# Two-column-piece chunks behind a sum, sums without waits, and gates ahead of values in a two-block network

## The chip, the cores and the metric

The kernel runs on one core of one Trainium2 chip (trn2). The metric is the time of one execution on the device, in microseconds (us). One further execution was recorded by the hardware profiler; all rows shown below come from that one.

## The reference, cut to what matters

The input has 256 tokens of width 2048; 16 learned tokens are put in front for the first block, so that has 272. All arithmetic is float32.

```python
def first_block(x, ...):                       # 272 tokens
    h = concat([meta, x])
    for layer in range(2):
        hn = rms_norm(h, norm_mix[layer])
        h = h + (mla_mixer(hn) if layer == 0 else rglru_mixer(hn))    # attention, then a linear recurrence
        h = h + swiglu(rms_norm(h, norm_ffn[layer]), ffn_w_gu[layer], ffn_w_down[layer])
    return rms_norm(h, norm_final)[:, 16:]

def second_block(x, ...):                      # 256 tokens
    for layer in range(2):
        proj = rms_norm_2(x, norm_gain[layer]) @ w_in[layer]          # queries, keys, values, gates, 8 forget columns
        # four mixers of 8 heads x 64: dilated, stick-breaking, block-selected, forgetting attention
        y = stack([o_a, o_b, o_c, o_d]) * silu(gate)
        x = x + y @ w_out[layer]
```

In the stick-breaking mixer the scores of a query row are needed only for keys to its left, so key rows 0 to 127 meet 256 query columns and key rows 128 to 255 meet 128.

## The kernel before

**Arithmetic.** Every large product is float32 in three passes on TensorE. A weight tile is split into a rounded high part (ScalarE, `hi`, written to `w_hi`) and a remainder (VectorE, `lo`, written to `w_lo`), the activations likewise (`x_hi`, `x_lo`; `hid_hi`, `hid_lo` in the feed-forward), and each 128 x 128 tile gives the matmuls high x high, high x low, low x high. `use_slot` issues them (L665): for each chunk `k` of 128 rows, for two output halves `outs`, three matmuls. Normally the weights are the stationary operand and the activations, one column a token, move (256 or 272 columns). With `moving_weights` the roles are exchanged; the values of the second block are made so, with 256 weight columns moving (264 in unit 0, where the 8 forget columns ride along, `VF`, `VF_SLOTS`).

**Slots and turns.** SP's queue loads weight slots (8 chunks x 256 columns, 1 MB; 11 chunks in the down products) into the four buffers of `raw`; the split parts have two buffers. Slot `n` is read by TensorE after waits on `lo_half` (first half) and `lo_made` (all of it), and it frees its buffers through `slot_half` and `slot_done`. A `turn` is four slots: 512 output columns, in two pairs `x` of PSUM banks, each pair the sum of two slots (chunks 0 to 7 and 8 to 15). The order of slots before is pair 0, pair 1, pair 0, pair 1. `behind[i]` runs other TensorE work after slot `i`, and a pair may be begun when `pair_free` says that its last result was read.

**Stages with 256 columns**, in order of time: the LRU output product (`LWO`, 1294 to 1392 us), the second feed-forward (`ffn(1, ...)`, 1392 to 2129 us: up products in turns of gate and up columns, down products in slots of 11 chunks), and the second block (two layers, to the end). The stages before have 272 columns.

**Sums.** The squares for a norm are summed over the partitions by one matmul with a matrix of ones, in `sum_squares` (L705). It stands behind the second slot of the next product, whose inputs are not yet divided by the norm; the division is done where results are read. With 256 tokens `sum_squares` ends in a wait for its own result (`ss_made`). There are four such places: in the second feed-forward, two in unit 0 of layer 0, one in unit 0 of layer 1.

**Units of the second block.** A layer has eight units of four heads, two units a mixer (units 2 and 3 are stick-breaking, 6 and 7 forgetting), and then the output product. A unit has two turns on TensorE: queries and keys (192 matmuls), then values and gates (192). In between and behind stand: `turn_probs2(u-1)`, the transposes of the unit before's probabilities (L997), or for a stick unit its products with triangular tables (L988 to L991), ahead of the second turn; `values2(u-1)` (L1006, L1007) and `head_squares(u)` (L1014) behind its first slot; in unit 1 `sum_forget` (L1051 to L1056) behind its second slot; and `scores2(u)` (L963 to L976) after the turn. Before, the second turn has values in pair 0 and gates in pair 1: values first half, gates first half, values second half, gates second half. ScalarE copies the values out (`values_gates`, L1598), VectorE multiplies the gates by the norm (L2322), ScalarE takes their silu.

The activations of the second block are in the tile `x_all`, the first four chunks of the output product's in `head_hl`; the output product's first turn is written out by hand in `late_half` (L1094).

Of the kernel before, what the change touches and what calls it, by code (L numbers as in the profile page):

```python
# [46 lines left out]
HD = 64  # L47
# [84 lines left out]
def build(nc, xT, vecs, tables, wf, mla_w_in, mla_w_uq, mla_w_ukv, mla_w_o, lru_w_in, lru_y_gates,  # L132
# [3 lines left out]
    with ExitStack() as ctx:  # L136
# [347 lines left out]
        VF_SLOTS = (B2.n + 4, B2.n + 6)  # L484
# [10 lines left out]
        def _(sp):  # L495
# [101 lines left out]
            def unit_slots(layer, u, part):  # L597
                for i in range(4):
                    c0, k0 = MIX * (2 * part + i % 2) + 256 * u, KD * layer + 8 * (i // 2)
                    n, src = B2.n + 4 * part + i, w2[:, k0:k0 + 8, c0:c0 + 256]  # L600
                    if u == 0 and n in VF_SLOTS:
                        sp.wait_ge(lo_made, n - RAW + 1 + 4 * LT * layer)
                        wide = slot_view(raw, n % RAW, 8, VF)
                        sp.dma_start(wide[:, :, 256:VF], wf2[:, k0:k0 + 8, :]).then_inc(wf_in[i // 2], 16)
# [36 lines left out]
        def _(pe):  # L641
            def use_slot(n, rn, kn, width, k0, a_hi, a_lo, outs, first, last, moving_weights=False, at_chunk=None,
                         more=None, ahead=None):

                hi, lo = slot_view(w_hi, n % 2, kn, width), slot_view(w_lo, n % 2, kn, width)
                half = 4 if kn == 11 else kn // 2
                for k in range(kn):
                    if k == 0 and n == 0:
                        pe.wait_ge(quarter_lo, 1)
                    elif k == 0:  # L650
                        pe.wait_ge(lo_half, n + 1 + 4 * rn)
                    if k == 2 and n == 0:
                        pe.wait_ge(lo_half, 1)
                    if k == half:
                        mm.then_inc(slot_half, 1)
                        pe.wait_ge(lo_made, n + 1 + 4 * rn)
                    if at_chunk is not None:
                        at_chunk(k0 + k)
                    x_of = (a_hi[:, k0 + k, :], a_lo[:, k0 + k, :])
                    if ahead is not None and k0 + k < 4:  # L660
                        x_of = (ahead[:, 0, k, :], ahead[:, 1, k, :])
                    for out, c in outs:
                        for i, (w, x) in enumerate(((hi, x_of[0]), (hi, x_of[1]), (lo, x_of[0]))):
                            l, r = (x[:, c], w[:, k, :]) if moving_weights else (w[:, k, c], x)
                            mm = pe.matmul(out, l, r, start=first and k == 0 and i == 0,  # L665
                                           stop=last and k == kn - 1 and i == 2)
                if more:
                    mm = more()
                mm.then_inc(slot_done, 1)
# [8 lines left out]
            def turn(place, rn, rp, kn, a_hi, a_lo, tokens, at_chunk=None, behind=None, values=False,  # L678
                     more=None, ahead=None, value_cols=256, in_last=None):

                for i in range(4):
                    x, last = i % 2, i >= 2
                    if not last:
                        pair_wait(x, place.p[x] + rp)
                    moving = values and x == 0
                    use_slot(place.n + i, rn, kn, value_cols if moving else 256, kn * last, a_hi, a_lo,
                             [(bank(2 * x + m, value_cols if moving else tokens), slice(P * m, P * m + P)) for m in range(2)],
                             not last, last, moving, at_chunk if x == 0 else in_last if last else None,
                             (more or {}).get(i), ahead)
                    if behind and i in behind:  # L690
                        behind[i]()

            def turns(place, count, kn, a_hi, a_lo, tokens, at_chunk=None, behind=None, add=0):

                turn(place, add, add, kn, a_hi, a_lo, tokens, at_chunk, behind)
                with pe.Fori(1, count) as r:
                    turn(place, r + add, r + add, kn, a_hi, a_lo, tokens)

            def sum_squares(nm, blocks, tokens, b=4, of=acc):
# [6 lines left out]
                if tokens == SEQ:  # L706
                    pe.wait_ge(ss_made, nm.n0 + 1)
# [177 lines left out]
            def ffn(f, nm, tokens):  # L885
                for half in range(2):
                    turns(up_place(f, half), FT, 8, packed(x_hi, tokens), packed(x_lo, tokens), tokens,
                          normed(nm) if half == 0 else None,
                          {1: lambda: sum_squares(nm, 8, tokens)} if half == 0 else None)
# [40 lines left out]
            for half in range(2):  # L930
                for i in range(4):
                    if half == 0:
                        if i < 2:
                            pair_wait(i, LWO.p[i])
                        else:
# [3 lines left out]
                             half == 0, half == 1, at_chunk=split_pairs(0) if i == 0 else None)  # L939
# [6 lines left out]
            for layer in range(2):  # L946
                def scores2(u):
# [86 lines left out]
                for u in range(UNITS):  # L1034
# [79 lines left out]
        def _(act):  # L1114
            def hi(n, rn, width, wider=False, between=None):
# [3 lines left out]
                if n >= 2:  # L1119
                    act.wait_ge(slot_done if wider or n == VF_SLOTS[0] else slot_half, n - 1 + 4 * rn)  # L1120
# [389 lines left out]
            for layer in range(2):  # L1510
# [30 lines left out]

                def stick_rounding(u):
                    if unit_kind(u)[0] == 1:
# [14 lines left out]
                for u in range(UNITS):  # L1558
# [19 lines left out]
                    def head_rsqrt():  # L1578
                        if u == 1:
                            act.wait_ge(f_chain, 3 + 3 * layer)  # L1580
                            act.activation(lf[:, 1, :], lf[:, 1, :], ACT.Exp, scale=-1.0).then_inc(f_act, 1)
                            act.wait_ge(f_act, 1 + 2 * layer)
                            act.activation(lf[:, 1, :], lf[:, 1, :], ACT.Ln, bias=1.0).then_inc(f_act, 1)
# [6 lines left out]
                    def values_gates(x):  # L1590
                        act.wait_ge(slot_done, n + 4 + x + 3 + 4 * rl)
                        if x == 0:
                            if u == 0:
                                act.wait_ge(r_tok_made, 1 + layer)
                                act.activation(lf[:, 0, :].rearrange("p (a b) -> p a b", a=2), ps[:, 0:2, 256:VF],
                                               ACT.Copy).then_inc(f_out, 1)
                            for tt in range(2):
                                c = act.activation(v2[:, tt, :], ps[:, tt, 0:256], ACT.Copy, scale=r_tok[:, tt, 0:1])  # L1598
                            c.then_inc(pair_free[0], 1)
# [3 lines left out]
                        else:  # L1603
                            act.wait_ge(pair_free[1], B2.p[1] + 2 * u + 2 + rl)
                            act.activation(g2[:], g2[:], ACT.Silu).then_inc(gate_made, 1)
# [5 lines left out]
                    turn(after(B2, 2 * u + 1), rl, W8, values_gates, W8, before_last=behind_norm)  # L1611
# [26 lines left out]
        def _(dve):  # L1638
# [515 lines left out]
            for layer in range(2):  # L2154
# [88 lines left out]
                for u in range(UNITS):  # L2243
# [12 lines left out]
                    for i in range(4, 6):  # L2256
# [7 lines left out]
                        lo(n + i, rl, W8)  # L2264
                    if u > 0:
                        turned(u - 1)
# [11 lines left out]
                    if u == 1:  # L2278
                        dve.wait_ge(f_act, 2 + 2 * layer)
                        for c in (0, HD):  # L2280
                            dve.tensor_tensor(lf_wide[:, :, c:c + 8], lf[:, 2, :].rearrange("p (a b) -> p a b", a=2),
                                              lf[:, 1, :].rearrange("p (a b) -> p a b", a=2), ALU.add)
                        dve.tensor_tensor(lf[:, 2, :], lf[:, 2, :], lf[:, 1, :], ALU.add).then_inc(f_ready, 1)
# [24 lines left out]
                    if u == 1:  # L2308
# [6 lines left out]
                                          ALU.subtract).then_inc(rows_made, 1)  # L2315
                    lo(n + 8, rl, W8)
# [3 lines left out]
                    if u == 0:  # L2320
                        dve.wait_ge(rstd_made, R_MADE[layer])
                    dve.tensor_tensor(g2[:], ps[:, 2:4, 0:SEQ], rms(SEQ), ALU.mult).then_inc(pair_free[1], 1)  # L2322
# [6 lines left out]
                    if u < UNITS - 1:  # L2329
                        lo(n + 9, rl, W8)  # L2330
                    if u == 0:
# [71 lines left out]
```

## Time and profile before

| | |
|---|---|
| runs (3) | 3099.99, 3102.19, 3102.22 us; median 3102.19 |
| profiled execution | 3128.11 us; span of its trace 3126.3 us |
| TensorE matmuls | 25,968, as many weight loads |
| moved by DMA | 551 MB, 176 GB/s on average |

PE is TensorE's matmul row and PEld its weight loads, DVE VectorE, ACT ScalarE, SPq the queue of SP that issues the weight transfers. The span is from the first to the last instruction. A matmul's duration in the trace is from its start to its modelled end; matmuls overlap, so the rate of a stream is its time divided by its matmuls, not that duration.

### The profile page before, as it was taken

How to read it: one execution, taken by the hardware profiler on the slowest of the kernel's cores; microseconds unless marked ns; L12 is line 12 of the kernel's file. 1: busy time of each engine (PE TensorE's matmuls, PEld its weight loads, DVE VectorE, ACT ScalarE, POOL GpSimd, SP SyncE). 2: the span in 40 equal slices, each digit the busy share in tenths (PEclk: the TensorE clock that was granted, in tenths of full speed). 3: DMA queues.
4: the chain of work that ended last, by engine and by line, in shares of the span. 5: the costliest groups of instructions: out<-in, count | busy, mean ns of one | idle time of the engine just before them, and what ended most of it. 6: DMA issues, size and time to landing. Idle time of an engine off the chain costs nothing.

```text
span 3126.3 us, 60496 instructions
## 1 busy us (share of the span) xinstructions
PE 3115.1 (100%) x25968; PEld 3085.1 (99%) x25968; DVE 1857.9 (59%) x2028; ACT 1604.5 (51%) x2085; POOL 0.2 (0%) x4
## 2 busy tenths in 40 slices
PE   9999999999999999999999999999999999999999
PEld 9999999999999999999999999999999999999999
DVE  7655555445555477765554455557667666766664
ACT  7654444334343366754443344446556665656663
POOL 0000000000000000000000000000000000000000
PEclk9999999999999999999999999999999999999999
DMA  7335555645556555565566455656656556656554
GB/s 239 117 122 179 179 180 179 192 154 175 178 179 195 160 176 179 176 197 183 183 213 188 162 185 183 209 175 170 172 171 174 166 171 191 177 169 176 169 162 148
DMA packets 530944, 551.10 MB, mean 176 GB/s; under 512 B 15472, under 2 KB 524528, under 8 KB 529648
## 3 DMA queue, kind: packets, MB, share of 16 engines
q1 hardware_dynamic: 530800, 549.00, 56.3%
q8 instruction: 112, 1.84, 0.2%
q14 instruction: 32, 0.26, 0.0%
HBM read 541.56 MB, written 2.10 MB: 174 GB/s over the span
## 4 chain that ended last, share of the span: by engine, by line
PE 96%; ACT 1%; DVE 1%; DMA 0%; issue 0%; SPq 0%; ACTq 0%; DVEq 0%
PE ps L665 88%; PE ps L737 2%; PE ps L1094 1%; PE ps L1006 1%; PE ps L805 1%; PE ps L997 1%; PE ps L1014 0%; PE ps L973 0%; PE ps L913 0%; PE ps L836 0%; PE ps L810 0%; ACT w_hi L1122 0%; DMA raw<-mla_w_in_dram 0%; PE ps L969 0%; PE ps L846 0%
## 5 line engine op out<-in xcount | busy, mean ns | idle before, releaser
L665 PE MATMUL ps<-x_all,w_hi 128*128 128x256 f32 (+1 forms) x11680 | 2091.7, 282 | 5.0 <-DVE x_all L1775 1.8
L665 PEld LDWEIGHTS ps<-x_all,w_hi 128*128 128x128 f32 x11680 | 1794.1, 188 | 14.4 <-issue 5.4
L665 PE MATMUL ps<-x_all,w_lo 128*128 128x256 f32 (+1 forms) x5840 | 1646.5, 282 | 0.0
L665 PEld LDWEIGHTS ps<-x_all,w_lo 128*128 128x128 f32 x5840 | 1105.1, 189 | 0.0
L1648 DVE TENSOR_TENSOR w_lo<-raw,w_hi 128x1024 fp32r<-128x1024 f32 (+3 forms) x496 | 650.8, 1313 | 560.8 <-ACT w_hi L1129 559.6
L1129 ACT ACTIVATE w_hi<-raw 128x1024 fp32r<-128x1024 f32 (+3 forms) x496 | 559.9, 1131 | 689.9 <-PE ps L665 669.8
L1642 DVE TENSOR_TENSOR w_lo<-raw,w_hi 128x1024 fp32r<-128x1024 f32 (+2 forms) x496 | 595.0, 1201 | 483.3 <-ACT w_hi L1122 480.7
L1122 ACT ACTIVATE w_hi<-raw 128x1024 fp32r<-128x1024 f32 (+2 forms) x496 | 513.2, 1036 | 374.5 <-PE ps L665 371.7
L665 PE MATMUL ps<-hid_hi,w_lo 128*128 128x272 f32 (+1 forms) x1408 | 400.9, 285 | 0.0
L665 PE MATMUL ps<-hid_hi,w_hi 128*128 128x272 f32 (+1 forms) x1408 | 400.5, 284 | 0.0
L665 PE MATMUL ps<-hid_lo,w_hi 128*128 128x272 f32 (+1 forms) x1408 | 400.0, 284 | 0.0
L665 PEld LDWEIGHTS ps<-hid_hi,w_lo 128*128 128x128 f32 x1408 | 267.5, 190 | 0.0
L665 PEld LDWEIGHTS ps<-hid_lo,w_hi 128*128 128x128 f32 x1408 | 265.1, 188 | 0.0
L665 PEld LDWEIGHTS ps<-hid_hi,w_hi 128*128 128x128 f32 x1408 | 264.5, 188 | 0.0
L665 PE MATMUL ps<-w_hi,x_all 128*128 128x256 f32 (+1 forms) x1024 | 182.1, 280 | 0.0
L665 PEld LDWEIGHTS ps<-w_hi,x_all 128*128 128x128 f32 x1024 | 156.2, 188 | 0.0
L665 PE MATMUL ps<-w_lo,x_all 128*128 128x256 f32 (+1 forms) x512 | 142.8, 279 | 0.0
L665 PEld LDWEIGHTS ps<-w_lo,x_all 128*128 128x128 f32 x512 | 96.0, 188 | 0.0
L1382 ACT ACTIVATE hid_hi<-gated 128x544 f32 (+3 forms) x44 | 28.4, 646 | 127.5 <-DVE gated L1944 127.5
L1379 ACT ACTIVATE sil<-sil 128x544 f32<-128x544 f32 (+1 forms) x44 | 28.4, 646 | 84.6 <-DVE sil L1936 84.6
L1195 ACT ACTIVATE sq<-h 128x512 f32<-128x512 f32 (+3 forms) x40 | 25.8, 644 | 78.1 <-DVE h L1724 70.5
L737 PE MATMUL ps<-c_hi,w_hi 128*128 128x272 f32 x224 | 65.3, 291 | 0.1
(290 smaller groups left out, 2120.1 us busy)
## 6 DMA issues: line engine op xcount, KB each, us to landing
raw<-ffn_w_gu_dram SPq DMA_DIRECT2D x176, 1024.0 KB, 5.0
raw<-w_in_dram SPq DMA_DIRECT2D x128, 1024.0 KB, 5.5
raw<-ffn_w_down_dram SPq DMA_DIRECT2D x64, 1408.0 KB, 6.5
raw<-w_out_dram SPq DMA_DIRECT2D x32, 1024.0 KB, 5.4
raw<-lru_w_in_dram SPq DMA_DIRECT2D x24, 1024.0 KB, 5.5
raw<-mla_w_o_dram SPq DMA_DIRECT2D x16, 1024.0 KB, 5.3
raw<-lru_w_o_dram SPq DMA_DIRECT2D x16, 1024.0 KB, 5.3
raw<-lru_y_gates_dram SPq DMA_DIRECT2D x8, 1280.0 KB, 5.5
```

What stands on the lines that cost most here:

```text
L665: mm = pe.matmul(out, l, r, start=first and k == 0 and i == 0, stop=last and k == kn - 1 and i == 2)
L737: mm = pe.matmul(out, wt[:, k, at:at + P], x[:, k, :], start=first and k == rows[0] and i == 0, stop=last and k == rows[-1] and i == 2)
L805: return pe.matmul(out(x, i), qn[:, x, q0:q0 + P], kn[:, x, 0:keys], start=start, stop=not start)
L997: mm = pe.transpose(ps[:, 4 + hd, a:a + P], s2[:, hd, a:a + P], tb("ident"))
L1006: pe.matmul(out, v2[:, 0, vh], p2[:, hd, 0:256], start=True, stop=False)
L1094: mm = pe.matmul(bank(2 * x + m, SEQ), w[:, k - 8, P * m:P * m + P], a[:, k, :], start=False, stop=k == KD - 1 and i == 2)
L1122: e = act.activation(h_part, r, ACT.Copy)
L1129: e = act.activation(h_part, r, ACT.Copy)
L1379: act.activation(sil[:, :, 0:tokens], sil[:, :, 0:tokens], ACT.Silu).then_inc(sil_made, 1)
L1382: act.activation(packed(hid_hi, tokens)[:, bass.ds(2 * r, 2), :], gated[:, :, 0:tokens], ACT.Copy).then_inc(hidhi_made, 1)
L1642: e = dve.tensor_tensor(l_part, r, h_part.bitcast(F32), ALU.subtract)
L1648: e = dve.tensor_tensor(l_part, r, h_part.bitcast(F32), ALU.subtract)
```

## The change

1. `sum_squares` no longer waits for its own result.
2. `use_slot` gets `in_halves`: for the chunks named there each matmul is issued as two of 128 moving columns with the same weights. It is used for chunk 8 of the first turn of the second feed-forward (the first chunk behind its sum) and for chunk 12 of the first slot of the second half in the LRU output product.
3. The second turn of a unit has the gates in pair 0 and the values in pair 1, one after the other: gates first half, gates second half, values first half, values second half. SP loads in that order, and the wide slots of unit 0 are the last two. ScalarE and VectorE read the results in that order; the silu comes ahead of the values' copies.
4. The forget sums of unit 1 stand behind the first slot, ahead of `head_squares`; the logarithms and additions that they need are issued earlier on ScalarE and VectorE.
5. In the stick scores the 128-column matmul comes ahead of the 256-column one.

```diff
-        VF_SLOTS = (B2.n + 4, B2.n + 6)
+        VF_SLOTS = (B2.n + 6, B2.n + 7)
...
                 for i in range(4):
-                    c0, k0 = MIX * (2 * part + i % 2) + 256 * u, KD * layer + 8 * (i // 2)
+                    column, half = (3 - i // 2, i % 2) if part else (i % 2, i // 2)
+                    c0, k0 = MIX * column + 256 * u, KD * layer + 8 * half
...
                             l, r = (x[:, c], w[:, k, :]) if moving_weights else (w[:, k, c], x)
+                            if k0 + k in in_halves:
+                                for at in (slice(0, P), slice(P, 2 * P)):
+                                    mm = pe.matmul(out[:, at], l, r[:, at], start=False, stop=False)
+                                continue
...
-                    x, last = i % 2, i >= 2
+                    x, last = (i // 2, i % 2 == 1) if values else (i % 2, i >= 2)
...
-                    moving = values and x == 0
+                    moving = values and x == 1
...
-                if tokens == SEQ:
-                    pe.wait_ge(ss_made, nm.n0 + 1)
...
                           {1: lambda: sum_squares(nm, 8, tokens)} if half == 0 else None,
+                          in_halves=(8,) if half == 0 and tokens == SEQ else ())
...
                             half == 0, half == 1, at_chunk=split_pairs(0) if i == 0 else None,
+                             in_halves=(12,) if half == 1 and i == 0 else ())
...
                         if m == 1:
-                            pe.matmul(ps[:, 4 + hd, 0:256], k[:, 0:P], q, start=True, stop=True)
-                            mm = pe.matmul(ps[:, 4 + hd, 256:384], k[:, P:256], q[:, P:256], start=True, stop=True)
+                            pe.matmul(ps[:, 4 + hd, 256:384], k[:, P:256], q[:, P:256], start=True, stop=True)
+                            mm = pe.matmul(ps[:, 4 + hd, 0:256], k[:, 0:P], q, start=True, stop=True)
...
+                        if u == 1:
+                            sum_forget()
                         head_squares(u)
                     behind = {0: behind_first}
-                    if u == 1:
-                        behind[1] = sum_forget
...
-                    act.wait_ge(slot_done if wider or n == VF_SLOTS[0] else slot_half, n - 1 + 4 * rn)
+                    act.wait_ge(slot_done if wider or n in VF_SLOTS else slot_half, n - 1 + 4 * rn)
...
+                    dve.wait_ge(slot_done, n + 6 + 4 * rl)
+                    if u == 0:
+                        dve.wait_ge(rstd_made, R_MADE[layer])
+                    if u > 0:
+                        dve.wait_ge(y_made, u + UNITS * layer)
+                    dve.tensor_tensor(g2[:], ps[:, 0:2, 0:SEQ], rms(SEQ), ALU.mult).then_inc(pair_free[0], 1)
                     lo(n + 8, rl, W8)
-                    dve.wait_ge(slot_done, n + 4 + 1 + 3 + 4 * rl)
...
-                    dve.tensor_tensor(g2[:], ps[:, 2:4, 0:SEQ], rms(SEQ), ALU.mult).then_inc(pair_free[1], 1)
```

## Rows read from the trace of the kernel before

**Rows 1.** The page: busy us of the engines, granted clock, chain by engine.
```profile
PE 3115.1 (100%) x25968; PEld 3085.1 (99%) x25968; DVE 1857.9 (59%) x2028; ACT 1604.5 (51%) x2085; POOL 0.2 (0%) x4
...
PEclk9999999999999999999999999999999999999999
...
PE 96%; ACT 1%; DVE 1%; DMA 0%; issue 0%; SPq 0%; ACTq 0%; DVEq 0%
```

**Rows 2.** Windows, L665 alone: window, its us, busy us (matmuls), clock, DMA.
```profile
1320.20:1393.74 73.54, 73.54 (x648) 73.50 (x648) 1.00 0.63 200
1394.39:2140.74 746.35, 746.35 (x6336) 746.30 (x6336) 1.00 0.58 186
```

**Rows 3.** Groups by form, same stretches: count, busy us, mean ns of one.
```profile
L665 PE MATMUL ps<-x_all,w_hi 128*128 128x256 f32 x432 | 73.6, 276 | 0.5 <-DVE x_all L1696 0.5
...
L665 PE MATMUL ps<-x_all,w_hi 128*128 128x256 f32 x2816 | 497.7, 281 | 0.1
...
L665 PE MATMUL ps<-hid_lo,w_hi 128*128 128x256 f32 x704 | 197.8, 281 | 0.0
```

**Rows 4.** Chain in the second block: start us, us, what.
```profile
2179.97 22.81 PE ps L665 x192
...
2212.37 5.66 PE ps L665 x48
...
2281.72 21.98 PE ps L665 x192
...
2382.26 21.99 PE ps L665 x192
...
2708.67 5.45 PE ps L665 x48
...
2979.54 22.82 PE ps L665 x192
```

**Rows 5.** Groups by form in unit 2's second turn, one short window for each slot.
```profile
L665 PE MATMUL ps<-w_hi,x_all 128*128 128x256 f32 x30 | 5.3, 279 | 0.0
...
L665 PE MATMUL ps<-x_all,w_hi 128*128 128x256 f32 x30 | 5.3, 276 | 0.0
...
L665 PE MATMUL ps<-w_hi,x_all 128*128 128x256 f32 x28 | 4.8, 276 | 0.0
...
L665 PE MATMUL ps<-x_all,w_hi 128*128 128x256 f32 x28 | 5.0, 281 | 0.0
```

**Rows 6.** Waits, whole span: engine waiting, for whom, us in total, times, longest.
```profile
PEld ps L665 <- PE ps L705: 1.8, 4, 0.5
```

**Rows 7.** Timeline of the weight loads around two sums (start us, us).
```profile
319.33 0.31 PEld L705 LDWEIGHTS ps<-acc,ones 128*128 128x128 f32 x2
319.69 0.42 PEld L665 LDWEIGHTS ps<-x_all,w_hi 128*128 128x128 f32 x2
320.05 0.19 PEld L665 LDWEIGHTS ps<-x_all,w_lo 128*128 128x128 f32 x1
...
1393.63 0.30 PEld L705 LDWEIGHTS ps<-acc,ones 128*128 128x128 f32 x2
1394.39 0.30 PEld L665 LDWEIGHTS ps<-x_all,w_hi 128*128 128x128 f32 x2 [0.46 <-PE ps L705]
1394.62 0.19 PEld L665 LDWEIGHTS ps<-x_all,w_lo 128*128 128x128 f32 x1
```

**Rows 8.** Chain, matmuls of 128 moving columns in the second block.
```profile
2202.78 1.31 PE ps L997 x12
...
2353.71 0.06 PE ps L989
2353.77 0.11 PE ps L990
```

**Rows 9.** Groups by form behind layer 0's last transposes (2552.8 to 2554.6 us).
```profile
L1094 PE MATMUL ps<-x_all,w_lo 128*128 128x256 f32 x6 | 1.7, 276 | 0.0
```

**Rows 10.** Waits and ScalarE's groups, whole span; SPq from the queue's own waits.
```profile
SPq L499 <- DVE w_lo L1648: 2620.3, 472, 11.7
...
DVE g L2322 <- PE ps L665: 29.7, 14, 3.3
...
ACT w_hi L1122 <- DMA raw<-mla_w_in_dram: 1.8, 2, 1.2
...
L1605 ACT ACT_TABLE_LOAD x16 | 20.5, 1283 | 0.3
...
L1598 ACT ACTIVATE v<-ps,r_tok 128x256 f32<-128x256 f32 x32 | 13.1, 462 | 0.0
```

More of the change, by code:

```diff
@@ L603, in unit_slots @@
                         wide = slot_view(raw, n % RAW, 8, VF)
-                        sp.dma_start(wide[:, :, 256:VF], wf2[:, k0:k0 + 8, :]).then_inc(wf_in[i // 2], 16)
+                        sp.dma_start(wide[:, :, 256:VF], wf2[:, k0:k0 + 8, :]).then_inc(wf_in[half], 16)
                         sp.dma_start(wide[:, :, 0:256], src).then_inc(landed[n % RAW], 16)
@@ L642, in use_slot @@
             def use_slot(n, rn, kn, width, k0, a_hi, a_lo, outs, first, last, moving_weights=False, at_chunk=None,
-                         more=None, ahead=None):
+                         more=None, ahead=None, in_halves=()):
                 hi, lo = slot_view(w_hi, n % 2, kn, width), slot_view(w_lo, n % 2, kn, width)
@@ L688, in turn, with turns @@
                              not last, last, moving, at_chunk if x == 0 else in_last if last else None,
-                             (more or {}).get(i), ahead)
+                             (more or {}).get(i), ahead, in_halves if i == 2 else ())
                     if behind and i in behind:
                         behind[i]()
-            def turns(place, count, kn, a_hi, a_lo, tokens, at_chunk=None, behind=None, add=0):
-                turn(place, add, add, kn, a_hi, a_lo, tokens, at_chunk, behind)
+            def turns(place, count, kn, a_hi, a_lo, tokens, at_chunk=None, behind=None, add=0, in_halves=()):
+                turn(place, add, add, kn, a_hi, a_lo, tokens, at_chunk, behind, in_halves=in_halves)
                 with pe.Fori(1, count) as r:
@@ L888, in ffn @@
                           normed(nm) if half == 0 else None,
-                          {1: lambda: sum_squares(nm, 8, tokens)} if half == 0 else None)
+                          {1: lambda: sum_squares(nm, 8, tokens)} if half == 0 else None,
+                          in_halves=(8,) if half == 0 and tokens == SEQ else ())
                     def hidden(k):
@@ L938, in _ @@
                              [(bank(2 * i + m, SEQ), slice(P * m, P * m + P)) for m in range(2)],
-                             half == 0, half == 1, at_chunk=split_pairs(0) if i == 0 else None)
+                             half == 0, half == 1, at_chunk=split_pairs(0) if i == 0 else None,
+                             in_halves=(12,) if half == 1 and i == 0 else ())
             with pe.Fori(2, 4) as r:
@@ L1540, in exps2, with forget_logs @@
                     e.then_inc(s_exp, 1)
+                def forget_logs():
+                    act.wait_ge(f_chain, 3 + 3 * layer)
+                    act.activation(lf[:, 1, :], lf[:, 1, :], ACT.Exp, scale=-1.0).then_inc(f_act, 1)
+                    act.wait_ge(f_act, 1 + 2 * layer)
+                    act.activation(lf[:, 1, :], lf[:, 1, :], ACT.Ln, bias=1.0).then_inc(f_act, 1)
                 def stick_rounding(u):
+                    if u == 0:
+                        forget_logs()
                     if unit_kind(u)[0] == 1:
@@ L1610, in behind_norm @@
                             split_ahead(yT, head_hl)
-                    turn(after(B2, 2 * u + 1), rl, W8, values_gates, W8, before_last=behind_norm)
+                    turn(after(B2, 2 * u + 1), rl, W8, gates_values, W8, before_last=behind_norm)
                 out_place = after(B2, 2 * UNITS)
@@ L2264, in _ @@
                         lo(n + i, rl, W8)
+                    if u == 1:
+                        dve.wait_ge(f_act, 2 + 2 * layer)
+                        for c in (0, HD):
+                            dve.tensor_tensor(lf_wide[:, :, c:c + 8], lf[:, 2, :].rearrange("p (a b) -> p a b", a=2),
+                                              lf[:, 1, :].rearrange("p (a b) -> p a b", a=2), ALU.add)
+                        dve.tensor_tensor(lf[:, 2, :], lf[:, 2, :], lf[:, 1, :], ALU.add).then_inc(f_ready, 1)
                     if u > 0:
@@ L2277, in _ @@
                         dve.tensor_copy(r_tok[:].rearrange("p a b -> p (a b)"), ps[:, 4, 32:48]).then_inc(r_tok_made, 1)
[L2278 to L2283, printed above, removed]
                     if is_normed:
```

33 lines of the change are left out of this document (13 added, 20 removed).

## The prediction

> **What bounds the kernel.** I read the page's busy shares first [rows 1]. TensorE's matmuls and its weight loads fill the span (100% and 99%), one load for every matmul; VectorE works 59% of the time and ScalarE 51%. The granted clock is full (2.4 GHz) in every slice, and the chain is 96% TensorE. So only two things can move the end: what TensorE is given to do, and the rate at which it does it. A wait on another engine costs only where it reaches TensorE.
>
> Then I looked at the rate, in the windows of the matmul line [rows 2]. Two stretches of the same form (128 stationary columns, 256 moving columns): in the LRU output product 648 take 73.54 us, 113.5 ns each; in the second feed-forward 6,336 take 746.35 us, 117.8 ns each. Clock and busy share are the same, and the engine waits for nothing in either. I call these the quick and the slow pace. They can be told apart by the mean duration of one matmul too, 276 and 281 ns [rows 3]; the down products, which read other tiles, have 281 ns as well, so the slow pace lasts through all 6,336.
>
> The chain in the second block shows what sets a pace [rows 4]. Of the 14 query and key streams of 192 matmuls, seven take 22.81 or 22.82 us and seven 21.98 or 21.99 us, with the same work and tiles. The pace is settled behind an interruption and then kept: the same 48 gates of unit 1 take 5.66 us in layer 0 and 5.45 in layer 1. All four streams behind stick scores are quick, of ten behind other scores three. Unit 2 shows how it passes between the parts of a turn [rows 5]: values first half slow (279 ns), then, behind other matmuls, gates first half quick (276), values second half quick (276), gates second half slow (281). So a step from gates to values keeps the pace and a step from values to gates turns it round. Five units in each layer have this pattern.
>
> **The change, part by part.**
>
> *Second feed-forward.* The sum of squares stands between the quick stretch and the slow one. Behind it the kernel now waits for its own sum, and 4 of the 4 such places leave the weight loads idle, 1.8 us together [rows 6]. The change takes the wait away and puts twelve 128-column matmuls in place of the first six of chunk 8. What is settled there holds for some 6,330 matmuls: 6,330 x (117.8 - 113.5) = 27.2 us if it comes out quick, nothing if slow. The trace has no 256-column sum without a wait and no such pieces in a stream. The nearest row for the pieces is the output product behind twelve 128-column transposes: there each matmul comes after one weight load, the loads set the rate, and the stream behind it (weights stationary, activations moving, as here) runs at 276 ns, the quick pace [rows 8, 9]. I therefore take quick, -27.2 us, and keep 0 as the other end.
>
> The Trainium skill speaks against this: its page "TensorE: Matmul & The Clock Gate" (section "Step-by-step: what each phase is for") says that the moving operand and the weight load have separate read ports, so that loading the next weights takes nothing from the running matmul. By that, nothing about the order of loads and matmuls could set a pace, and this term would be 0. The trace, with 113.5 and 117.8 ns for the same form [rows 2], agrees with that page only if something else sets the pace.
>
> *No waits behind sums* (four of them: second feed-forward, two in layer 0, one in layer 1). With the wait, 0.99 us pass from the sum's first weight load to the third load of the stream behind it (1393.63 to 1394.62); the 272-column sum, which has no wait, needs 0.72 us (319.33 to 320.05) [rows 7]. That is 0.27 us, a little more because 256 columns are shorter: I take 0.3 x 4 = -1.2 us, between 0 and the 1.8 us of [rows 6]. The two streams of unit 0 behind such sums can change pace too (94 x 4.3 ns = 0.4 us each layer): left at 0.
>
> *Pieces, two places* (chunk 8 of the feed-forward, chunk 12 in the LRU output product). Each piece has its own weight load. Twelve transposes of 128 columns take 1.31 us, 109 ns each; a single 128-column matmul whose weights were loaded ahead takes 0.06 us, the next 0.11 [rows 8]. So twelve pieces cost between 12 x 0.06 = 0.7 and 1.3 us, in place of 6 x 0.1135 = 0.7: 0 to +0.6 us a place. I take the upper end, since every piece needs a load: +1.3 us in all. In the LRU output product the stream is quick already; should the pieces turn it, 640 x 4.3 ns = +2.8 us, in the range only.
>
> *Gates in front of values.* The order in the second turn of a unit becomes gates, gates, values, values, with the probabilities' transposes ahead of the first and the values product of the unit before between first and second. The first gates now follow the transposes, where the late half of the output product was quick [rows 9] and the values of before slow: 48 x 4.3 ns = 0.2 us. The last three have only steps that keep the pace (gates to gates, gates to values), so the slow last 48 of ten units become quick: another 0.2 us. Together 10 x 0.42 = -4.2 us; the four other units I leave at 0. Ends: -5.9 (all 14) to +4.9 us (every stream slow).
>
> *Narrow stick scores first.* Same eight matmuls a unit, order turned, so the last is 256 wide, as in the other scores. Behind those, seven of ten streams are slow [rows 4]. I take slow for the four streams that are quick now: 4 x 0.83 = +3.3 us; the other end is 0. The ten behind other scores can flip either way (7 x -0.83 to 3 x +0.83); left at 0.
>
> *Moved at no price, and under which cover.* VectorE reads the gates of a unit after the second slot instead of the fourth; today it sits waiting for TensorE there, 29.7 us in 14 waits [rows 10], so the read comes earlier and the weight splits queued behind it are not held. ScalarE's values copies (462 ns each, two) now come behind the last slot of the turn; the next user of that bank pair is the second slot of the next unit, a score block and 48 matmuls (5.4 us at the least) later. Without that cover it would be some 2 us a unit. The forget logarithms move ahead of a weight split on ScalarE and can delay it by two activations and their table loads (1.28 us each) [rows 10]; splits run a slot and a half ahead, about 8 us. The weight transfers of a turn come in another order with the same sizes; SP's queue spends 2,620 us waiting for free slots, and ScalarE waited for a weight transfer only in the first product [rows 10], so the wide slots' new place hides.
>
> **Sum.** -27.2 - 1.2 + 1.3 - 4.2 + 3.3 = -28.0 us. The profiled execution took 3128.1 us (span 3126.3 and 1.8 us around it); 28.0 less is 3100.1. The median of the runs is 3102.2, 25.9 us less than the profiled one, and I set the difference against it: 3102.2 - 28.0 = 3074.2 us.
>
> **Rivals.** 0.2% of the time (6.2 us) is about what can be told from no change.
>
> 1. *No flip where it counts.* Either the pieces leave the feed-forward slow, or the runs without a profile have it quick already: what the profiled execution takes more than the median (25.9 us) is close to the 27.2 us of the slow pace there, and nothing else in the trace is idle for so long. For: 4 of 4 sums with a wait ended slow, and no row shows the pieces. Against: the wait is for TensorE's own sum, so there is little that a profile could shift. Time: 3102.2 - 1.2 + 1.3 - 4.2 + 3.3 = 3101 us, no measurable change. The page of the Trainium skill named above leads here too, with the same sum.
> 2. *Half a flip.* The up products (4,224) go quick, the down products read other tiles and fall back: 2,112 x 4.3 ns = 9.1 us less gain, 3083 us. For: in unit 2 a change of tiles' roles turned the pace. Against: the slow pace passed into the down products and back unchanged [rows 3].
> 3. *Slower.* The runs have the feed-forward quick today and the pieces settle it slow. The place is chunk 9 of the first up product, the price 27.2 us on top of rival 1, 3128 us; it decides as soon as some 1,440 of the 6,330 matmuls (6.2 us) run slow that were quick. For: the 25.9 us again, and of streams behind other interruptions many are slow. Against: the transposes' rows [rows 8, 9].
>
> **Chances.** Forecast 0.46, half a flip 0.08, no flip 0.30, slower 0.16. Forecast and half a flip are faster by over 0.2%, and 0.01 of the no-flip case with lucky streams in the second block: faster 0.55; same 0.29; slower 0.16. The forecast's own range is 3066 to 3083 (second-block streams some 8 us either way, waits and pieces 2 us). To leave out no more than 2 in 10 the range goes to the no-flip case with its unknowns, 3104; the slower case is left out. Predicted: 3074 us, 3066 to 3104.
>
> **What would show it.** In the profile after, the window over the second feed-forward should hold 6,330 matmuls in about 718 to 720 us at 276 ns; 746 us there is rival 1, a mix of 276 for the up and 281 for the down products is rival 2. The idle weight loads behind sums should be gone. Twelve 128-column matmuls should stand at two places with 1.3 us each. A unit's second turn should show 48 gates at 5.45 us and then 144 matmuls at 16.3 us; query and key streams behind stick scores 22.8 us. The prediction is wrong if the pace behind the pieces is slow, or if the profile gains 28 us and the runs do not.

## The result, and the profile after

The changed kernel takes 3090.81 us (median of 19 runs, 3089.80 to 3092.99). That is 11.4 us (0.37%) less than the 3102.19 us that the prediction started from. I had forecast 28.2 less, 3074 us. The result lies in the range but far from the point.

Timed beside it, the kernel before showed something that its three first runs had not: over 19 runs, those three among them, its median is 3127.19 us, in two groups, 9 runs from 3099.99 to 3103.14 and 10 from 3127.19 to 3130.94, with nothing in between. The ratio over all of them is 0.9919 [0.9897, 0.9941], and it hangs on how many fell into either group: the changed kernel is 11.1 us under the median of the 9 (3101.92) and 39.0 under that of the 10 (3129.79). The three runs given first happened to lie in the lower group, the profiled execution (3128.11) in the upper one. The changed kernel has one group.

The page of the changed kernel: busy us of the engines, granted clock, chain by engine.

```profile
PE 3077.4 (100%) x25980; PEld 3047.4 (99%) x25980; DVE 1856.9 (60%) x2028; ACT 1603.5 (52%) x2085; POOL 0.2 (0%) x4
...
PEclk9999999999999999999999999999999999999999
...
PE 96%; ACT 1%; DVE 1%; DMA 0%; issue 0%; SPq 0%; ACTq 0%; DVEq 0%
```

TensorE is as full as before [rows 1] and has 12 matmuls more (24 pieces for 12 matmuls); it needs 37.7 us less for them, at the same full clock (2.4 GHz). So the rate changed, not the work. The windows of the main matmul line, in the LRU output product and the second feed-forward (window, its us, busy us with matmuls and loads, clock, DMA):

```profile
1321.40:1394.15 72.75, 72.75 (x642) 72.75 (x642) 1.00 0.62 201
1396.00:2112.90 716.90, 716.90 (x6326) 716.90 (x6327) 1.00 0.60 193
```

Both now run at 113.3 ns a matmul, where the second had 117.8 [rows 2]. The groups by form of that second window say the same of the up and the down products:

```profile
L670 PE MATMUL ps<-x_all,w_hi 128*128 128x256 f32 x2810 | 477.9, 276 | 0.0
...
L670 PE MATMUL ps<-hid_lo,w_hi 128*128 128x256 f32 x704 | 194.3, 276 | 0.0
```

276 ns, the quick pace's mean, in place of the 281 of [rows 3]. The chain shows the two places of the pieces and a unit of the second block (start us, us, what):

```profile
1320.04 1.53 PE ps L668 x12
1321.56 72.84 PE ps L670 x642
1394.40 0.43 PE ps L710 x2
1394.83 1.29 PE ps L668 x12
...
2226.28 1.31 PE ps L1002 x12
2227.59 5.46 PE ps L670 x48
...
2252.70 21.98 PE ps L670 x192
2276.97 5.65 PE ps L670 x48
2284.17 16.55 PE ps L670 x144
2302.33 21.97 PE ps L670 x192
```

All 14 query and key streams now take 21.97 or 21.98 us, those behind stick scores too (2302.33, say); in [rows 4] seven took 22.81 or 22.82. The 48 gates behind transposes are quick (5.46), those behind stick products, four in all, slow (5.65). The 144 matmuls behind them are quick in each unit from the second on.

### The profile page after: what moved, and what is told of

The parts are those of the page before. It is cut to its first block, busy times and chain, and to the rows that moved or that the text cites. A ratio compares the mean times of both kernels' runs of the same rounds, so it can differ in the third digit from the quotient of the medians.

```text
span 3088.7 us, 60516 instructions
## 1 busy us (share of the span) xinstructions
PE 3077.4 (100%) x25980; PEld 3047.4 (99%) x25980; DVE 1856.9 (60%) x2028; ACT 1603.5 (52%) x2085; POOL 0.2 (0%) x4
## 4 chain that ended last, share of the span: by engine, by line
PE 96%; ACT 1%; DVE 1%; DMA 0%; issue 0%; SPq 0%; ACTq 0%; DVEq 0%
PE ps L670 88%; PE ps L740 2%; PE ps L1099 1%; PE ps L1011 1%; PE ps L808 1%; PE ps L1002 1%; PE ps L1019 0%; PE ps L978 0%; PE ps L917 0%; PE ps L839 0%; PE ps L813 0%; ACT w_hi L1127 0%; DMA raw<-mla_w_in_dram 0%; PE ps L974 0%; PE ps L849 0%
## 5 line engine op out<-in xcount | busy, mean ns | idle before, releaser
L670 PE MATMUL ps<-x_all,w_hi 128*128 128x256 f32 (+1 forms) x11672 | 2065.8, 281 | 3.8 <-DVE w_lo L1650 1.3
```

## The experiments

I call the two groups of runs of the kernel before "lower" (3098.5 to 3103.1 us in all that follows) and "upper" (3126.5 to 3130.9).

**The kernel before again** (no edit).

> The kernel before, unchanged. Theory A (the wait behind the sum leaves the pace of the second feed-forward to chance): its times fall into two groups some 27 us apart, near 3102 and 3129 us, with few in between, and in the profile the second feed-forward is at 276 ns a matmul where the execution takes about 3102 us and at 281 ns where it takes about 3129 us; all other stages last the same as in the profile of before within 1 us. Rival B (something outside the second feed-forward makes the groups): a 3102 us profile has it at 281 ns and another stage shorter by 27 us.

Six runs: 3101.7 and 3101.8, the others 3126.6 to 3127.8. Two groups again, so the three first runs were no fair sample. The profiled one took 3127.81. A later profile of the same kernel took 3101.35:

> The kernel before once more, for its profile alone. By theory A about four of ten executions are of the 3102 us group; in such a one the stretch between the second feed-forward's sum and the sum of unit 0 is 719 us with matmuls of 276 ns, in the other group 747 us with 281 ns, and all else within 1 us of the profile of before.

Windows of the matmul line over output product and feed-forward, first of the 3127.81 us execution, then of the 3101.35 us one:

```profile
1320.30:1393.84 73.54, 73.54 (x648) 73.50 (x648) 1.00 0.62 201
1394.49:2141.10 746.61, 746.51 (x6336) 746.30 (x6336) 1.00 0.58 186
```

```profile
1320.05:1396.44 76.39, 76.39 (x648) 76.35 (x648) 1.00 0.60 193
1397.09:2115.60 718.51, 718.38 (x6336) 718.18 (x6336) 1.00 0.60 193
```

One kernel, two executions, and each of the two stretches has the other's pace: 73.54 and 746.61 us against 76.39 and 718.51. The 28.1 us of the feed-forward less the 2.85 of the product are 25.3 of the 26.5 us between the two executions. Most of the rest is in the second block, where six query and key streams are slow in the first and five in the second ([rows 4] had seven). The profiler does not cause it: profiled executions are found in either group, as are runs without a profile. Nor does the chip alone: on one chip all 17 runs of the kernel before (and the profiled 3101.35) were in the lower group, and in a later series on that chip 2 of 9. So the runs do not look like independent draws; something that lasts through a series seems to bear on the group, and no run here shows what. In all, 43 of 74 timed runs are in the lower group. Each group splits again by 1 to 3 us (11 runs up to 3100.0, 32 from 3100.9; 24 up to 3128.2, 7 from 3129.0). That is about what the output product's pace is worth, and the three profiles fit it, but it is not shown for the other runs.

**No waits behind sums, nothing else.**

```diff
-                if tokens == SEQ:
-                    pe.wait_ge(ss_made, nm.n0 + 1)
```

> The kernel before without the waits behind the four sums, nothing else. Theory A with the pieces as the cause: without wait and without pieces the stream behind the sum is slow every time, as behind the wait-free sums of unit 0 in the profile of the changed kernel (117.8 ns), so all runs in one group near 3128 us. Rival C (taking the wait away is enough, the pieces do nothing): all runs near 3101 us. Rival D (nothing settles the pace): two groups as in the kernel before.

3127.06 us (4 runs, 3126.13 to 3127.80), all in the upper group, on a chip where 4 of 11 runs of before were in the lower one. The profile's window over the feed-forward, and the weight loads around its sum:

```profile
1394.19:2140.60 746.41, 746.41 (x6336) 746.36 (x6336) 1.00 0.58 186
```

```profile
1393.83 0.30 PEld L705 LDWEIGHTS ps<-acc,ones 128*128 128x128 f32 x2
1394.16 0.41 PEld L665 LDWEIGHTS ps<-x_all,w_hi 128*128 128x128 f32 x2
1394.50 0.19 PEld L665 LDWEIGHTS ps<-x_all,w_lo 128*128 128x128 f32 x1
```

From the sum's load to the third load behind it 0.67 us pass, 0.99 with the wait [rows 7]: 0.32 us saved, as forecast. The pace is not helped. Four runs of one group could be chance, with 7 of 11 runs of before in it; the midway pair below adds four more whose stream is slow behind this sum.

**The feed-forward parts alone** (no waits, pieces at both places; the second block as before), and **the pieces behind the feed-forward's sum alone** (waits kept).

> The kernel before without waits and with both sets of pieces; the second block as before. Theory A: one group of runs near 3101 us (3102 less 1.2 for waits, 1.3 more for the pieces), second feed-forward at 276 ns. Rival D: two groups. Theory on the second block: its two layers last 497 and 488 us as before, since nothing there is changed but the waits.

> The kernel before with the twelve pieces at chunk 8 of the second feed-forward and nothing else; the sums keep their waits. Theory (the pieces alone settle the quick pace, whatever interrupts TensorE ahead of them): feed-forward quick in every run (about 719 to 720 us), one group at 3100 to 3104 us. Rival (the pieces are right only where the sum has no wait): two groups as in the kernel before, 3100 to 3104 and 3126 to 3130 us, or one near 3128 us.

3100.45 us (3099.64 to 3100.77) and 3100.12 us (3099.85 to 3101.70), four runs each, all in the lower group, while 7 of 11 runs of before on the first chip and 3 of 11 on the second were in the upper one. The feed-forward's window in the second kernel:

```profile
1394.92:2112.40 717.48, 717.48 (x6330) 717.42 (x6330) 1.00 0.60 193
```

Quick, with the wait or without it. Four lower runs alone could be chance here too, with 8 of 11 runs of before in that group. What follows the other sums of this same execution, shown below, excludes it: the pieces do it alone.

**The second block's parts alone** (waits kept, no pieces).

> The kernel before with the second block's changes alone (gates ahead of values, forget sums earlier, narrow stick scores first); waits kept, no pieces. Theory A: two groups again, each some 9 to 10 us shorter than those of the kernel before, near 3092 and 3119 us; the second block's 14 query and key streams all at 22.0 us. Rival E (the second block's gain needs what the pieces do before it): query and key streams as before, seven at 22.8 us, and a gain of 4 us at most.

3091.44, 3092.83, 3117.06 and 3117.06 us: two groups, the lower one some 10 us under the lower runs of before on that chip (3102.3 to 3102.8), the upper one as far under the upper (3126.5 to 3127.9). In its profile all 14 query and key streams are quick, with no piece ahead of them. So the second block's parts give some 10 us, where I had -0.9 for gates and stick scores together, and they do not choose the feed-forward's pace.

**Stick scores wide first again** (the rest as changed).

```diff
-                            pe.matmul(ps[:, 4 + hd, 256:384], k[:, P:256], q[:, P:256], start=True, stop=True)
-                            mm = pe.matmul(ps[:, 4 + hd, 0:256], k[:, 0:P], q, start=True, stop=True)
+                            pe.matmul(ps[:, 4 + hd, 0:256], k[:, 0:P], q, start=True, stop=True)
+                            mm = pe.matmul(ps[:, 4 + hd, 256:384], k[:, P:256], q[:, P:256], start=True, stop=True)
```

> The changed kernel with the stick scores in their old order (256 columns first). If the narrow-first order keeps the pace: the four query and key streams behind stick scores go to 22.8 us and the time rises by 3.3 us, to 3094. If the pace comes from the stream ahead of the scores (now quick values, before gates) and is carried through them: no change, 3091 us. In the kernel before, the query and key stream was slow behind quick last gates and quick behind slow last gates at all twelve scores without forget terms; if the gates' form, not the stick scores' order, does that, the first outcome is not needed.

3094.29 us (3093.24 to 3096.31, 10 runs), about 3.5 more than the change. In its chain the stream behind a unit's stick scores stands beside one behind other scores:

```profile
2204.99 21.98 PE ps L670 x192
...
2303.79 22.81 PE ps L670 x192
```

The four streams behind stick scores are slow, the ten others quick: 4 x 0.83 = 3.3 us. So narrow-first keeps the quick pace here, worth what I had booked as its cost.

**Without the pieces in the output product**, and **one pair in place of twelve pieces** (only the chunk's first matmul is cut; the edit shown is this one's), both the rest as changed.

```diff
-                            if k0 + k in in_halves:
+                            if k0 + k in in_halves and i == 0 and c.start == 0:
```

> The changed kernel without the pieces in the LRU output product; those behind the second feed-forward's sum stay. If the stall ahead of chunk 12 settles the pace there by itself (quick in each profile so far): 0.6 us less, 3090 us, one group. If the stall leaves it to chance: some runs 2.3 us longer (642 matmuls at the slow pace less 0.6). If the second feed-forward's pace depends on it: runs near 3118 us.

> The changed kernel with only the first of the six matmuls of each named chunk in two pieces, so 2 pieces in place of 12 at both places. If any piece behind the sum settles the pace: the second feed-forward at 276 ns in every run and 1.0 us less for ten pieces fewer at two places, 3090 us. If it takes the row of pieces: slow or by chance, some or all runs near 3118 us.

3090.21 us (6 runs: four from 3089.7 to 3090.2, two at 3092.0 and 3093.0) and 3089.40 us (5 runs, 3088.86 to 3091.76). Without the pieces two runs lie some 2.4 us above the others. The output product's pace would fit by the arithmetic, but this is not shown: no profile caught such a run, and single runs as far above the rest are found with the pieces in place too (3092.99 of the changed kernel, 3091.76 of the pair). One pair does what twelve pieces do. In the chain it takes 0.41 us and 0.17 us at the two places, the twelve 1.53 and 1.29:

```profile
1320.30 0.41 PE ps L668 x2
...
1394.53 0.17 PE ps L668 x2
```

**The pieces in the output product alone** (waits kept). From the profiles so far I had come to think that a sum with a wait turns the pace round: quick product, slow feed-forward, or the reverse.

> The kernel before with the twelve pieces at chunk 12 of the LRU output product and nothing else; the sums keep their waits. Theory (pieces settle the quick pace; a sum with a wait turns the pace round): the output product is quick in every run (about 74 us behind its chunk 12), so the second feed-forward is slow in every run (about 747 us), one group of runs at 3126 to 3129 us, where the kernel before has two groups. Rival (what settles the feed-forward is chance at its own sum, whatever came before): two groups again, 3100 to 3104 and 3126 to 3130 us, with the output product quick in both.

3098.79, 3099.31, 3099.58 and 3127.98 us: two groups. The chain of the 3099.31 us execution, and its windows:

```profile
1319.51 1.52 PE ps L667 x12
1321.03 72.84 PE ps L669 x642
1393.87 0.45 PE ps L709 x2
```

```profile
1320.87:1393.71 72.84, 72.84 (x642) 72.80 (x642) 1.00 0.62 200
1394.36:2112.50 718.14, 718.14 (x6336) 718.14 (x6336) 1.00 0.61 193
```

Product quick, sum with its wait, feed-forward quick. My theory of the turn is refuted: the pace ahead of the sum does not decide the one behind it. I then compared what follows the other sums with a wait. Chains around the sum of layer 1, in the 3127.81 us and the 3101.35 us execution of the kernel before:

```profile
2638.26 0.45 PE ps L705 x2
2638.75 17.41 PE ps L665 x144
```

```profile
2612.20 0.45 PE ps L705 x2
2612.69 17.05 PE ps L665 x144
```

Where the feed-forward was slow this stream is slow too (17.41 us, of which 96 matmuls have 256 columns), where it was quick this is quick (17.05). It is the same at the four sums of each profile of a kernel that has the waits and no pieces behind them: all four slow in three profiles, all four quick in two. The sixth profile with waits is that of the pieces behind the feed-forward's sum alone. Its sum of layer 1 is followed by a slow stream, and so are both sums of unit 0 in layer 0:

```profile
2610.22 0.45 PE ps L709 x2
2610.71 17.41 PE ps L669 x144
```

This execution was a slow one, then, and behind the pieces, after the same wait, its feed-forward is quick all the same. So the pace behind a sum with a wait is no toss at each sum. It goes with the execution.

**What a pair does.** A pair put into the middle of a slow stream (no waits, no other pieces; third slot of the first up turn of the feed-forward's second half), and a second pair at that place in the kernel with one pair at either place, where the stream is quick. The lines that place the first:

```diff
-                          {1: lambda: sum_squares(nm, 8, tokens)} if half == 0 else None)
+                          {1: lambda: sum_squares(nm, 8, tokens)} if half == 0 else None,
+                          in_halves=(8,) if half == 1 and tokens == SEQ else ())
```

> The kernel before without the waits behind sums, and one pair of 128-column pieces not behind the sum but in the middle of the feed-forward, at the third slot of the first turn of its second half (up products, about 372 us behind the sum), in a stream that nothing interrupts there. Theory A (a pair sets the quick pace wherever it stands): the first half of the feed-forward stays slow as in the run without the waits (about 3,168 matmuls at 117.8 ns), the second half is quick: 27.2 / 2 = 13.6 us less than that kernel's 3127.1, 3113 to 3114 us. Theory B (only what follows an interruption can settle a pace): the pair changes nothing, 3126 to 3128 us.

> The changed kernel with one pair of pieces at either place, and one pair more at the third slot of the first turn of the feed-forward's second half, where the stream is quick already. Theory A (a pair sets the quick pace): the stream stays quick, 719 us for the feed-forward, 3089.4 us as with the two pairs alone, within 0.5. Rival (a pair turns a pace round, and stood only ahead of streams that were slow): the second half goes slow, 13.6 us more, 3103 us. Theory B gives 3089.4 us too.

3113.04 us (3112.64 to 3113.77) and 3089.23 us (3088.46 to 3090.41), four runs each. The windows before and behind the midway pair, first in the slow stream, then in the quick one:

```profile
1393.76:1767.07 373.31, 373.31 (x3168) 373.24 (x3168) 1.00 0.58 187
1767.24:2126.20 358.96, 358.96 (x3167) 358.95 (x3167) 1.00 0.60 192
```

```profile
1394.64:1753.63 358.99, 358.99 (x3167) 358.95 (x3167) 1.00 0.61 194
1753.80:2112.80 359.00, 359.00 (x3167) 358.96 (x3167) 1.00 0.61 192
```

3,168 matmuls at 117.8 ns, one of them cut in two, and 3,167 at 113.3: the pair sets the quick pace in a running stream, with no interruption near it, and leaves a quick one quick. It neither toggles nor needs a stall. 14.0 us less than the kernel without waits, 13.6 forecast.

**Pairs at the other slow starts** (behind the first sum of unit 0 in either layer, at chunk 1 behind stick products), and **pieces of 128 and 144 columns behind the first feed-forward's sum**, both on top of the two single pairs.

> The changed kernel with one pair of pieces (the first matmul of the chunk) in place of twelve at both places, and one such pair more at each place where its profile still shows a slow start: chunk 8 behind the sum in unit 0 of either layer, chunk 1 of the first gates slot behind stick products (four units). Theory: each slow start becomes quick: about 90 matmuls in each unit 0 and 40 in each of four units, some 340 x 4.4 ns = 1.5 us less than with the two pairs alone, 3087.5 to 3089 us against 3089.4; profile with no slow stretch behind sums and stick products. Rival (the pieces settle a pace only where loads already run one a matmul): these starts stay slow, 3089 to 3090 us.

> The changed kernel with one pair of pieces at both places, and a pair of 128 and 144 columns also at chunk 8 of the first feed-forward (272 columns), behind its sum. Theory of the quick pace as a thing of a matmul of 256 columns beside its loads: the 272-column stream takes 123.3 ns a matmul all through, and has no second pace: no change beyond 0.3 us, 3089 to 3090 us. Rival (any stream has two paces, and the first feed-forward has the slow one): some 6,300 matmuls go quicker by about 4 ns, 27 us less, 3062 to 3064 us.

3088.91 us (6 runs, 3088.15 to 3089.77) and 3089.44 us (3089.33 to 3089.50, four). The first has the lowest median here, 0.5 us under the two single pairs (3089.40), a third of what I expected of it, and 0.3 under the kernel with a third pair (3089.23); the runs of all three overlap. Its starts did go quick, but in the profile unit 1's gates behind transposes, quick in the changed kernel, were slow this time, and so was the rest of that turn (they are slow in three more profiles with pieces too):

```profile
2174.75 1.31 PE ps L1002 x12
2176.06 5.66 PE ps L670 x48
```

So transposes do not always leave a quick pace, as [rows 9] had made me think. In the second kernel the 272-column stream takes what it took without pieces:

```profile
319.38:500.00 180.62, 180.62 (x1465) 180.62 (x1466) 1.00 0.55 179
```

123.3 ns a matmul, in the up products. The down products of that feed-forward, where I had expected the same, run at another rate, 124.8 ns, and so they do in the kernel before (801 matmuls in the same 100 us):

```profile
600.00:700.00 100.00, 100.00 (x801) 100.00 (x801) 1.00 0.51 163
```

So at 272 columns a rate goes with the product, and the pair changed none: no second pace of one product was found.

## Why the prediction was wrong

**The step that failed is the last one of the sum**: "the median of the runs is 3102.2, 25.9 us less than the profiled one, and I set the difference against it". The -28.0 came from a profile with a slow feed-forward; the three runs had a quick one and had nothing of the 27.2 us to give. That is the second half of rival 1, which I had priced and whose arithmetic (25.9 against 27.2) I had seen; only the profiler, on which I had laid it there, has no part in it. I took the runs and the profile for the same execution at two speeds, where they were two settings of one stretch. Set against the profiled execution, the same sum is 3100.1; the profiled execution of the changed kernel took 3090.5, 37.6 us less than that of before.

**Second feed-forward, -27.2.** The quick pace behind the pieces and the size hold: 28.1 us by the two windows of the kernel before (746.61 and 718.51), in every execution that had it slow. That the pieces set it I had taken from one row, a quick stream behind transposes, and that row is no rule (unit 1's gates, above). So this was in part luck; what shows it is the midway pair, and the slow sums in the same execution as a quick feed-forward behind pieces. All 62 runs with pieces behind that sum, over nine kernels, fit a quick one; of the kernel before 31 of 74 do not. From the rule that I quoted of the Trainium skill ("TensorE: Matmul & The Clock Gate", section "Step-by-step: what each phase is for") I had concluded that this term would be 0. The rule speaks of read bandwidth alone, and the conclusion was mine. The midway pair contradicts it: 117.8 and 113.3 ns on its two sides. Whether loads and moving columns share a port, no run shows.

**No waits, -1.2.** 0.32 us at the sum of the feed-forward, as forecast. What I had left at 0 is that the wait's absence bears on the pace too: behind 20 norm sums of 256 columns that have neither wait nor pieces (the feed-forward's in two profiles, the first of unit 0 in either layer in nine) the stream is slow 20 times. In the changed kernel's chain, the one of layer 1:

```profile
2606.12 0.43 PE ps L710 x2
2606.55 16.96 PE ps L670 x144
```

16.96 us, where 144 quick ones take 16.33. It is no rule for every sum without a wait: behind the second sum of unit 0 in layer 0, which stands inside a slot, the stream is slow in six profiles and quick in four. First in the changed kernel, then in the one with a third pair (durations in ns, shortest/median/longest):

```profile
L670 PE MATMUL ps<-x_all,w_hi x14: 281/281/281, 2123.5 to 2125.7; 128*128 128x256 f32 x14
```

```profile
L670 PE MATMUL ps<-x_all,w_hi x14: 276/276/277, 2122.8 to 2125.0; 128*128 128x256 f32 x14
```

In the feed-forward, with neither wait nor pieces, the slow pace came each time, in both profiles and, by their times, in all eight runs of the kernel without waits and of the midway one ahead of its pair.

**Pieces, +1.3.** As forecast. Behind the feed-forward's sum twelve take 1.29 us in place of 0.68 (6 x 113.3 ns): +0.6. In the output product the 1.53 holds the start behind a stall as well; 1.53 + 72.84 = 74.37 us against 73.69 in the kernel without pieces there: +0.7. The median of the kernel with single pairs is 1.4 us lower.

**Gates in front -4.2, narrow scores +3.3, other streams 0.** Sum -0.9, measured about -10 (the second block's parts alone). Two terms were mis-sized: the narrow scores, +3.3 where it should have been no cost, and the other streams, 0. The ten streams behind other scores, left at 0, and the stick streams together gave 7 x 0.83 = -5.8, since all 14 are quick; the narrow-first order cost nothing. (The seven were a sample too: in the two later profiles of the kernel before six and five are slow.) The rest, some 4.3, is the gates' and values' share, near the forecast -4.2. I had read the pace behind scores as theirs, when it hung on what stood ahead of them as well. My rule for a turn (gates to values keeps, values to gates turns) foretold the 144 quick matmuls, but with the turn at the sum refuted, it is a description of these rows and no mechanism.

**Median to median.** Of the 11.4 us, second block -10.1, output product quick in place of slow (two of the three runs, by their times) -2.8, pieces +1.3, the feed-forward's wait -0.3: -11.9.

**Open:** what in an execution decides the pace behind its sums with a wait, why a sum without one mostly leaves the slow pace, and what in the pair sets the quick one. The start times in the traces tell only where the 4.5 ns lie. At either pace each weight load starts 3.3 ns, on average, after the start of the matmul before its own, so their order is the same; from a load's start to that of its matmul 110.0 ns pass in the quick streams and 114.4 in the slow ones (output product and feed-forward, in the first profile of before and in that of 3101.35 us).

## What to carry to other kernels

When a profiled execution and the timed runs differ by as much as one term of the sum, they may not be the same execution: find which stretch differs before setting the sum against either, and take more runs than three. Compare matmuls of one form by time over count in each stretch; if two rates appear, a single matmul cut in two at the head of the stream is a cheap probe, and here a cure. A cure found at one place must be tried in the middle of a stream too, or one mistakes what it does.

## What the runs showed of the hardware

- A stream of 128 x 128 weights with 256 moving columns and one load for each matmul has two steady rates at the full granted clock, 113.3 and 117.8 ns; either lasted through 6,300 matmuls, and which one it was differed between executions of one program (behind sums with a wait), but was the same at all such sums of one execution.
- By the start times in two profiles, the difference lies between the start of a weight load and that of its matmul: 110.0 ns at the quick rate, 114.4 at the slow one.
- One matmul cut into two of 128 columns set the quick rate inside a running slow stream, for 0.17 us, and left a quick one quick.
- At 272 columns the up products ran at 123.3 ns and the down products at 124.8; a pair at the head of the up products did not change that.
